# Which engine adds the first 104 gathered expert rows, and which PSUM banks the units beside it may use

## What was changed

`on_vector` loses its first condition: among picks 0 to 103, too, only every fourth is added by VectorE. The others get a diagonal on ScalarE and two matmuls on TensorE, which stand in TensorE's list at the groups among the units of tile 1. The running sums of tile 0 therefore hold PSUM banks 4 and 5 during these units, so the pool `misc` is cut to (2, 3) at the start of tile 1's units and to (2, 3, 6, 7), not six banks, after `x1`. `slot_done` of the picks concerned, for which POOL's next gather into the slot waits, is the matmul's signal in place of VectorE's.

```
 def on_vector(n):
 
-    return n < 2 * AMONG or n % 4 == 0
+    return n % 4 == 0
...
             def late(tt, what, i=0, half=0):
                 here = slice(tt * 128, (tt + 1) * 128)
                 if what == "fT":
+                    pools.update({"misc": (2, 3)})
                     te.wait_ge(sig("xn"), NORMED[f"f{tt}"])
                     rows_T(xn[:, tt, :], f"fT{tt}")
...
                     if tt:
-                        pools.update({"misc": (2, 3, 4, 5, 6, 7)})
+                        pools.update({"misc": (2, 3, 6, 7)})
```

## The computation

```
def peer_ffn(xn, w_peer_q, sub_keys, expert_u, expert_v):
    ...
    expert_idx = jnp.take_along_axis(cand_idx, pick, axis=-1)
    gates = jax.nn.softmax(best, axis=-1)
    def step(args):
        xc, ic, gc = args
        u = expert_u[ic]
        hval = jnp.einsum('cd,chkd->chk', xc, u).astype(jnp.float32)
        a = (gc * jax.nn.gelu(hval, approximate=False)).astype(xc.dtype)
        return jnp.einsum('chk,chkd->cd', a, expert_v[ic])
```

## Where the time went without the edit

| | us |
|---|---|
| median of 3 runs | 1601.34 |
| lowest, highest | 1595.36, 1605.41 |
| profiled execution | 1595.36 |
| its span in the trace | 1594.1 |
| VectorE busy | 1020.0 |
| TensorE matmul busy | 1203.8 |
| mean DMA rate | 306 GB/s |

### Its profile

The page is one execution under the profiler, slowest core; times in us unless marked ns, Lnnn a source line. Parts: engine busy times, 40 slices in busy tenths (PEclk is TensorE's granted clock), DMA queues, the critical chain, the costliest instruction groups (busy, mean ns, idle before and its releaser), DMA issues.

```text
span 1594.1 us, 13816 instructions
## 1 busy us (share of the span) xinstructions
PE 1203.8 (76%) x4822; PEld 753.5 (47%) x4822; DVE 1020.0 (64%) x2230; ACT 305.9 (19%) x701; POOL 376.9 (24%) x285
## 2 busy tenths in 40 slices
PE   2988999979899899778776384857474666666666
PEld 2875555645676664575564362423361222222222
DVE  6188977763221221258766788876687788888765
ACT  2152111212000220110101222222121132222211
POOL 0001211210000000023333243222327545444430
PEclk9999999979999899899989697788788988888888
DMA  9633443442898556579999799689769999999995
GB/s 374 235 116 127 176 158 120 165 183 78 333 368 313 187 193 264 226 326 383 425 424 423 317 417 379 263 344 393 278 256 400 421 422 421 422 421 421 421 422 240
DMA packets 56230, 488.46 MB, mean 306 GB/s; under 512 B 6497, under 2 KB 8801, under 8 KB 10081
## 3 DMA queue, kind: packets, MB, share of 16 engines
q0 software_dynamic: 36864, 268.45, 41.2%
q1 hardware_dynamic: 18144, 215.55, 34.6%
q10 hardware_dynamic: 1152, 3.59, 0.6%
HBM read 486.51 MB, written 1.05 MB: 306 GB/s over the span
## 4 chain that ended last, share of the span: by engine, by line
PE 36%; DMA 27%; DVE 20%; issue 4%; ACT 2%; POOL 0%; another core or an unknown queue 0%; DVEq 0%; SPq 0%; ACTq 0%; POOLq 0%
PE ps L403 20%; DMA ring<-in_euv,arena 15%; DVE xr L1677 5%; DMA arena<-in_euv,arena 5%; DMA ring<-in_w 5%; PE ps L480 5%; PE ps L767 5%; DVE arena L1650 3%; PE ps L805 3%; DVE ring L1650 2%; PE ps L933 2%; DMA ring<-in_wout 1%; DMA ring<-in_ba 1%; DVE arena L1257 1%; PE ps L419 1%
## 5 line engine op out<-in xcount | busy, mean ns | idle before, releaser
L2139 POOL DMA_INDIRECT arena<-in_euv,arena x165 | 218.0, 1321 | 703.2 <-DVE arena L1644 335.5
L403 PE MATMUL ps<-hT,ring 128*128 128x128 f32 (+1 forms) x2320 | 328.1, 307 | 53.4 <-DMA ring<-in_w 34.6
L403 PEld LDWEIGHTS ps<-hT,ring 128*128 128x128 f32 x2320 | 314.2, 210 | 75.6 <-DMA ring<-in_w 41.6
L1650 DVE CUSTOM_DVE_ANT_0 arena<-arena 128x1024 f32<-128x1024 f32 x165 | 200.8, 1221 | 57.6 <-DMA arena<-in_euv,arena 57.1
L933 PE MATMUL ps<-arena 128*128 128x512 f32 x232 | 136.7, 743 | 78.0 <-ACT arena L2049 78.0
L933 PE MATMUL ps<-ring,arena 128*128 128x512 f32 x188 | 107.3, 728 | 48.5 <-ACT arena L2049 48.5
L2139 POOL DMA_INDIRECT ring<-in_euv,arena x82 | 104.4, 1274 | 161.9 <-DVE xr L1677 92.4
L1677 DVE SCALAR_TENSOR_TENSOR xr<-arena,xr 128x1024 f32<-128x1024 f32 x107 | 137.4, 1284 | 6.5
L403 PE MATMUL ps<-arena 128*128 128x128 f32 (+4 forms) x684 | 116.9, 320 | 31.9 <-ACT arena L1741 27.6
L933 PEld LDWEIGHTS ps<-arena 128*128 128x128 f32 x232 | 52.0, 236 | 162.0 <-ACT arena L2049 104.9
L767 PE MATMUL ps<-ring,hT 128*128 128x512 f32 x256 | 124.9, 640 | 4.2 <-DMA ring<-in_wout 2.8
(11 more groups left out here) (292 smaller groups left out, 1195.5 us busy)
## 6 DMA issues: line engine op xcount, KB each, us to landing
ring<-in_w SPq DMA_DIRECT2D x32, 2048.0 KB, 11.3
ring<-in_ada SPq DMA_DIRECT2D x12, 2048.0 KB, 8.0
ring<-in_qkv SPq DMA_DIRECT2D x12, 2048.0 KB, 8.2
ring<-in_gates SPq DMA_DIRECT2D x8, 2048.0 KB, 7.7
ring<-in_g SPq DMA_DIRECT2D x8, 2048.0 KB, 8.0
ring<-in_pq SPq DMA_DIRECT2D x8, 2048.0 KB, 9.3
ring<-in_wp SPq DMA_DIRECT2D x5, 2048.0 KB, 7.7
ring<-in_wout SPq DMA_DIRECT2D x4, 2048.0 KB, 10.5
```

The costliest lines, as they stand in the source:

```text
L403: ins = te.matmul(o, l, r, start=(i == 0), stop=(i == len(pairs) - 1))
L1650: ins = v.tensor_tensor_reduce(out=x, in0=x, in1=xn[:, tt, :], scale=1.0, scalar=0.0, op0=ALU.mult, op1=ALU.add, accum_out=hv[:, n % 16:n ...
L2139: gp.indirect_dma_start(slots[i], None, A["euv"], bass.IndirectOffsetOnAxis(ap=idx[:, n // 16 % 4, e % 16:e % 16 + 1].bitcast(U32), axis=0 ...
```

## Timing with the edit

Change in run time: +5.2%.

The changed kernel takes 1683.89 us (median of 4 runs, 1681.0 to 1684.15) against 1600.94 before, a ratio of 1.0516 with a 95% interval of 1.0481 to 1.0551: 83 us slower. The forecast was 1697 us, in a range of 1630 to 1760.

The account below looks back on a forecast made before the run. DMA was taken to bound the eight up/down pairs, VectorE the norm-to-peer-query units, and gathers the tail. The profiled 1595.4 us plus 60.8 and 40.6 for the first two gave 1697 us, range 1630 to 1760.

Parts of the forecast that it names:

- The tail is fixed and the region's length passes on one to one: 1204 to 1572 us, gather-bound: keeps its 368 us, so gains or losses in front reach the end nearly one to one.
- In the first stretch VectorE's relief is worth nothing, and DMA stops leading: Eight up/down pairs, 711 to 874 us: DMA covers VectorE's relief; DMA need falls to 300 GB/s, share about 0.75.
- The trip of 3.0 us behind each `up`: Serial path from ScalarE's relu through VectorE's shares to TensorE's first row matmul: 3.0 us at eight groups, 24 us.
- The rows: Moved additions on TensorE, 1.98 us each (bounds 1.85 and 2.28): 30 rows, 59 us, before 874 us; 46 rows, 91 us, after.
- The waits of the second stretch: Norm, projections, attention and peer query, 874 to 1204 us: TensorE waits of 81 us in a forecast length of 370.6 us.
- The pools: Smaller `misc` pool during the second tile's units: costs nothing, as four banks remain and evacuations follow within a unit.
- relieved and room: Rival, 711 to 1204 us: VectorE is relieved, TensorE has room, 1557 us at best if waits stay under 38 us; chance 0.08.
- the third rival: 711 to 1204 us: rows at 2.28 us, waits half as long again, 1751 us; more if slots free late; chance 0.15.
- The two rules that I had weighed: TensorE, 711 to 874 us: activity releases the clock throttle (total 1685); LDWEIGHTS busy, 93 of 163 us, gives headroom (no rise).

Follow-up runs that it names:

- e6: Kernel before with the smaller misc pools alone, all additions of picks 0 to 103 on VectorE: 1605.7 us, ratio 1.001.
- e1: Changed kernel with TensorE adding the same rows one group later among the units: 1581.7 us, ratio 0.988 to the kernel before.
- e7: Changed kernel with TensorE adding the rows two groups later among the units: 1628.8 us, ratio 1.016 to the kernel before.
- e3: Kernel before with small pools, plus 78 matmul pairs on constant data at the moved rows' places, without waits: 1608.0 us, ratio 1.004.
- e8: Changed kernel plus three matmuls of zeros ahead of the waiting row at seven groups behind an up unit: 1673.2 us, ratio 1.043.

## Afterwards

### Why the prediction was right, and which of its terms missed

*The tail is fixed and the region's length passes on one to one:* right; 393.9 and 393.1 us. From the first feed-forward matmul to the last unit it is 572.7 us, where I had about 595.

*In the first stretch VectorE's relief is worth nothing, and DMA stops leading:* right, TensorE's lines lead the chain. But the DMA share is 0.89 (I wrote about 0.75) at 343 GB/s (300). I had taken the bytes as fixed; 343 GB/s x 214.7 us are 74 MB and not 67, because more gathers came into the longer stretch (40.4 MB of them, 33.7 before).

*The trip of 3.0 us behind each `up`:* right, 770.47 to 773.50. For the sum of waits I had 37 us; 34.2 were measured, in nine waits.

*The rows:* mis-sized. I took 1.98 us; they took about 2.4, above my upper bound of 2.28, at a granted clock of 0.90 and 0.88 and with 33 waits in front of them. I also miscounted them: group 19's additions stand at `group 20`, behind the last `down`, so the first stretch has 28 rows and not 30, the second 47 and the rest 3. Against it stood another term: I left the units at 127.4 us with their slow parts, but the weight waits had gone and the units fell to 180.5 - 67.1 = 113.4. The lower clock did not go away, it moved from the units to the rows. That is +8, -14 and, with the waits, -3: 214.7 instead of 223.8. In the second stretch likewise: units 170.7 instead of 198.5, rows 111.6 instead of 91. But there the mean granted clock also rose as a whole, from 0.79 to 0.88, and I had left the units at their old clock without a reason.

*The waits of the second stretch:* 81 forecast, 358.0 - 282.3 = 75.7 idle. Norm and softmax as forecast: late gathers no longer hold the norm, and the softmax's idle time took rows up. I had read only the longest of the eight softmax waits, and not the second norm's 19.3 us. All in all +31.8 us instead of +40.6.

*The pools:* right, within the 0.3% that e6 can tell.

*The rivals:* "relieved and room" did not come about, by the bound I gave: all waits under 38 us; they are 110. But the order was the whole matter. e1 has 78 rows on TensorE and is faster than before: its idle time in the region is 45 us, over my bound of 38, but its busy time is 421 us and not 455. Most of that difference is the second stretch, which I had left at its old clock (0.79 before, 0.93 in e1). The condition was nearly right and I didn't see how cheaply it is met. In the third rival, slots that come free too late, I asked whether a gather still lands in three group times. It does (none was waited for); in e7, with one group time left, it does not. The rival's sum does not follow its own words: waits "half as long again" would be 56 and 122 us, not 45 and 105, and the total about 1779 us, not 1751. So the high end of my range was too low for the case that it was to hold.

*The two rules that I had weighed:* on the clock gate I priced 12 us in the first stretch and kept the row. For the changed kernel's first stretch that held (0.90, no rise), for its second it did not (0.88, from 0.79); in the first stretch the clock rose where the waits were filled or gone (e3 1.00, e1 0.99). On headroom, weight loads are busy 102.8 of 161.5 us in e3 and matmuls 160.9: the added work did fit, but into waits and slow units, and TensorE was left 0.6 us idle.

The closeness of 1697 to 1684 is in part luck: over both stretches the rows took 28 us more than I gave them, the units 42 us less and the waits 8 us less.

### What to carry to other kernels

When work goes from a busy engine to one with idle time, ask where in that engine's list it stands and what is ready when the list gets there. Here the matmuls alone cost 6 us, the wait alone 18, both 60, and the real rows one group later gain 20 us. Then count what the delay holds: eight slots bore one group of it and not two.

### What I had not expected

A wait on TensorE cost more than its length: with the waits gone (e1), 42 of the 106 us saved in the two stretches are busy time, some 38 of them that of the same matmuls, at a granted clock of 0.99 and 0.93 and not 0.90 and 0.88. And added matmuls can shorten a stretch: 18 us of zeros in seven waits took 10 us off it (e8).
